# Attention heads worked in pairs on halves of the TensorE array

**Profiler page.** One profiled execution on the slowest core, in us unless ns is written; L12 is line 12 of the kernel. 1 busy time (PEld: TensorE's weight loads), 2 busy tenths in 40 slices (PEclk: granted clock), 3 DMA queues, 4 the chain that ended last, 5 costly groups with the idle time before them and its releaser, 6 DMA issues.

```text
span 1882.4 us, 21773 instructions
## 1 busy us (share of the span) xinstructions
PE 1792.6 (95%) x9216; PEld 1003.8 (53%) x9216; DVE 550.4 (29%) x1370; ACT 255.5 (14%) x592; POOL 32.3 (2%) x44
## 2 busy tenths in 40 slices
PE   5999999888999999999999899999999989998997
PEld 2454544655777777777666665443444333433442
DVE  2305756543322244210224753221101010101012
ACT  3121132221000000000022321100101000100010
POOL 0001000000000000000010000000000000000000
PEclk8999989889999999999979789999999989998999
DMA  9221522134665588553302019999999999999996
GB/s 349 98 78 44 198 105 89 46 106 155 225 201 179 175 274 296 194 179 101 124 32 81 1 45 333 322 335 378 389 389 393 390 393 389 393 387 394 388 394 256
DMA packets 227089, 437.46 MB, mean 232 GB/s; under 512 B 9640, under 2 KB 79656, under 8 KB 226856
## 3 DMA queue, kind: packets, MB, share of 16 engines
q1 hardware_dynamic: 226984, 435.99, 64.1%
HBM read 434.92 MB, written 1.05 MB: 232 GB/s over the span
## 4 chain that ended last, share of the span: by engine, by line
PE 86%; DVE 5%; SPq 3%; DMA 3%; issue 1%; ACT 1%; POOL 0%; POOLq 0%; DVEq 0%; ACTq 0%
PE bank L1206 16%; PE bank L1094 15%; PE bank L556 11%; PE bank L1219 8%; PE bank L1150 7%; PE bank L1101 5%; PE bank L671 3%; SPq L1420 3%; PE bank L1157 2%; PE bank L852 2%; PE bank L689 2%; DMA mem<-in_moe_w_down 1%; PE bank L592 1%; PE bank L874 1%; DVE mem L1830 1%; PE bank L1191 1%
## 5 line engine op out<-in xcount | busy, mean ns | idle before, releaser
L1094 PE MATMUL bank<-mem,X 128*64 128x512 f32 (+1 forms) x1536 | 320.4, 564 | 0.7 <-issue 0.7
L1206 PE MATMUL bank<-mem 128*128 128x256 f32 x1408 | 313.2, 381 | 1.5 <-ACT mem L1521 1.5
L1206 PEld LDWEIGHTS bank<-mem 128*128 128x128 f32 x1408 | 267.7, 191 | 50.8 <-issue 14.3
L556 PE MATMUL bank<-mem 128*128 128x512 f32 (+1 forms) x592 | 218.5, 526 | 8.0 <-DVE mem L2224 4.2
L1094 PEld LDWEIGHTS bank<-mem,X 128*64 128x64 f32 x1536 | 105.2, 138 | 179.7 <-issue 172.3
L1521 ACT ACTIVATE mem<-bank 128x512 f32<-128x512 f32 (+3 forms) x208 | 96.4, 479 | 738.7 <-PE bank L1206 446.7
L556 PEld LDWEIGHTS bank<-mem 128*128 128x128 f32 x592 | 115.3, 198 | 103.9 <-issue 96.9
L1830 DVE TENSOR_TENSOR GATE<-GATE,bank 128x256 f32<-128x256 f32 (+1 forms) x72 | 23.9, 359 | 479.7 <-ACT GATE L1521 479.7
L1219 PE MATMUL bank<-mem 128*128 128x512 f32 x352 | 158.1, 592 | 0.0
L1150 PE MATMUL bank<-mem,GATE 128*64 128x512 f32 x640 | 144.5, 593 | 0.0
L1521 ACT ACTIVATE GATE<-bank 128x256 f32<-128x256 f32 (+2 forms) x120 | 41.2, 371 | 531.0 <-PE bank L1094 369.9
(11 more groups left out here) (242 smaller groups left out, 1432.4 us busy)
## 6 DMA issues: line engine op xcount, KB each, us to landing
mem<-in_moe_w_gate SPq DMA_DIRECT2D x80, 1024.0 KB, 15.0
mem<-in_moe_w_up SPq DMA_DIRECT2D x80, 1024.0 KB, 14.7
mem<-in_moe_w_down SPq DMA_DIRECT2D x40, 2048.0 KB, 16.5
mem<-in_w_ada SPq DMA_DIRECT2D x24, 1024.0 KB, 5.7
mem<-in_w_ada SPq DMA_DIRECT2D x10, 2048.0 KB, 7.9
mem<-in_ffn_w_gate SPq DMA_DIRECT2D x20, 1024.0 KB, 5.5
mem<-in_ffn_w_up SPq DMA_DIRECT2D x20, 1024.0 KB, 8.3
mem<-in_ffn_w_down SPq DMA_DIRECT2D x20, 1024.0 KB, 10.0
```

The source lines that it names most:

```text
L556: last = mm(o, lhsT(k), rhs(k), start=(k == 0), stop=(k == KD - 1))
L1094: last = mm(o[64 * h:64 * h + 64, 0:n], xe[:, k, 0:64], gu[:, k, :, n // 2 * h:n // 2 * h + n // 2], start=k == 0, stop=k == KD - 1)
L1206: last = mm(TILE_BANKS[n % 3][:, 256 * w:256 * w + 256], gu[:, k, w, f * P:f * P + P], ht[:, k, 256 * J:256 * J + 256], k == 0, k == KD - 1)
```

**Old kernel.**

- median of 3 runs: 1887.54 us (1879.33 to 1887.70)
- profiled execution: 1884.22 us, span 1882.4 us
- granted clock, mean: 0.957
- TensorE matmul busy: 1792.6 us (95%)
- TensorE weight loads: 1003.8 us (53%)
- VectorE busy: 550.4 us (29%)
- ScalarE busy: 255.5 us (14%)
- scores matmuls (L852): 53.5 us busy

**Task.**

```python
# one block of 128 queries; band = 384 local keys, plus 256 context keys and a sink
s_loc = jnp.where(valid, jnp.einsum('bqhgd,bkhd->bhgqk', qb, kb).astype(F32), -jnp.inf)
s_ctx = jnp.einsum('bqhgd,bkhd->bhgqk', qb, k_ctx).astype(F32)
s_snk = jnp.broadcast_to(sink[None, :, :, None, None], s_ctx.shape[:-1] + (1,))
p = jax.nn.softmax(jnp.concatenate([s_loc, s_ctx, s_snk], axis=-1), axis=-1).astype(v.dtype)
return (jnp.einsum('bhgqk,bkhd->bqhgd', p[..., :band], vb)
        + jnp.einsum('bhgqk,bkhd->bqhgd', p[..., band:-1], v_ctx))
```

**Modification.** Units are taken in the order of heads j and j+4, so the two units of a pair use the two key/value heads. The scores of a pair are issued together: the operands of head j lie in partitions 0 to 63, those of head j+4 in partitions 64 to 127, and they write different banks. The value products of a pair are issued together and turned round: the values are the weights (64 columns), the transposed exponents are streamed, and the two heads write partitions 0 to 63 and 64 to 127 of the same columns. The result is the transposed output, so once a block ScalarE copies it out (`ot`) and TensorE transposes it back (`turn_values`) before VectorE scales it. In each slot the other work comes first, then the pair's values, the turn of one unit, and the scores of the next pair. On VectorE the masks of the next pair come after the other work of the even slot; on ScalarE the exponent of unit `i+2` is last. The waits on `o_free` that later stages held are gone.

```diff
@@ -193,6 +193,7 @@
         sc = WORK[:, 2560:3584].rearrange("p (i d) -> p i d", i=2)
         pr = WORK[:, 3584:4608].rearrange("p (i d) -> p i d", i=2)
         pt = WORK[:, 4608:5632].rearrange("p (i d) -> p i d", i=2)
+        ot = [tokp[:, i, 0:512] for i in range(2)]
         rope = [y_v[:, i, 0:320] for i in range(4)]
 
         xn = y_v
@@ -482,7 +483,7 @@
             return len(blocks_out(layer)) // 2
 
         def units(layer):
-            return [(b, h) for b in blocks_out(layer) for h in range(HEADS)]
+            return [(b, j + GROUP * g) for b in blocks_out(layer) for j in range(GROUP) for g in range(KV_HEADS)]
 
         def keys_of(b):
             return (0, NTOK) if b < 2 else (SEQ, NTOK)
@@ -512,7 +513,11 @@
 
         def att_norm_at(layer, b):
 
-            return min(8 * b + 10, 8 * len(blocks_out(layer)))
+            return min(8 * b + 10, 8 * len(blocks_out(layer)) + 1)
+
+        def values_out_at(b):
+
+            return 8 * b + 8
 
         def y_told_at(layer, b):
 
@@ -838,46 +843,71 @@
                 V.drained()
                 us = units(layer)
                 turned = {}
+
+                def scores(n):
+
+                    two = []
+                    for u in (n, n + 1):
+                        two.append((u, V.open()))
+                    for u, o in two:
+                        b, h = us[u]
+                        g, j = h // GROUP, h % GROUP
+                        lo, hi = keys_of(b)
+                        V.close(mm(o[:, 0:hi - lo], qt[64 * g:64 * g + 64, j, b * P:b * P + P],
+                                   kt[64 * g:64 * g + 64, lo:hi]))
+
+                def turn(u):
+
+                    lo, hi = keys_of(us[u][0])
+                    c.hear(p_ready)
+                    o = S.open()
+                    for x in range((hi - lo) // P):
+                        last = nc.tensor.transpose(o[:, x * P:x * P + P], pr[:, u % 2, x * P:x * P + P], ident)
+                    S.close(last)
+                    turned[u] = S.n
+
+                def values(n):
+
+                    b, j = us[n]
+                    lo, hi = keys_of(b)
+                    blocks = (hi - lo) // P
+                    pe.wait_ge(a_free, turned[n + 1])
+                    for x in range(blocks):
+                        for g in range(KV_HEADS):
+                            last = mm(O_BANKS[b % 2][64 * g:64 * g + 64, j * P:j * P + P],
+                                      tokp[:, lo // P + x, COL_V + g * HD:COL_V + g * HD + HD],
+                                      pt[:, (n + g) % 2, x * P:x * P + P], x == 0, x == blocks - 1)
+                    if j == GROUP - 1:
+                        last.then_inc(o_full, 1)
+
+                def turn_values(b):
+
+                    c.hear(o_free)
+                    o = V.open()
+                    for j in range(GROUP):
+                        last = nc.tensor.transpose(o[:, j * P:j * P + P], ot[b % 2][:, j * P:j * P + P], ident)
+                    V.close(last)
+
+                scores(0)
                 for i in range(len(us) + 2):
                     for n, t in enumerate(GATE_TILES if layer == 0 else []):
                         if i == ADA_EVERY * (n + 1):
                             ada_products(0, t)
                         if i == ADA_EVERY * (n + 1) + 1:
                             ada_sums()
-                    if i < len(us):
-                        b, h = us[i]
-                        g, j = h // GROUP, h % GROUP
-                        lo, hi = keys_of(b)
-                        o = V.open()
-                        V.close(mm(o[:, 0:hi - lo], qt[64 * g:64 * g + 64, j, b * P:b * P + P],
-                                   kt[64 * g:64 * g + 64, lo:hi]))
+                    for b in blocks_out(layer):
+                        if i == att_norm_at(layer, b):
+                            turn_values(b)
                     x_rows_out(layer, i)
-                    if 1 <= i <= len(us):
-                        b, h = us[i - 1]
-                        lo, hi = keys_of(b)
-                        c.hear(p_ready)
-                        o = S.open()
-                        for x in range((hi - lo) // P):
-                            last = nc.tensor.transpose(o[:, x * P:x * P + P], pr[:, (i - 1) % 2, x * P:x * P + P],
-                                                       ident)
-                        S.close(last)
-                        turned[i - 1] = S.n
-                    if i >= 2:
-                        b, h = us[i - 2]
-                        lo, hi = keys_of(b)
-                        g, n = h // GROUP, (hi - lo) // P
-                        pe.wait_ge(a_free, turned[i - 2])
-                        if h == 0 and b >= 2:
-                            c.hear(o_free)
-                        for x in range(n):
-                            kb = lo // P + x
-                            last = mm(O_BANKS[b % 2][:, h * HD:h * HD + HD], pt[:, (i - 2) % 2, x * P:x * P + P],
-                                      tokp[:, kb, COL_V + g * HD:COL_V + g * HD + HD], x == 0, x == n - 1)
-                        if h == HEADS - 1:
-                            last.then_inc(o_full, 1)
                     hyena(layer, i)
                     if layer == 1:
                         scan(i)
+                    if i % 2 == 0 and 2 <= i <= len(us):
+                        values(i - 2)
+                    if i < len(us):
+                        turn(i)
+                    if i % 2 == 0 and i + 2 < len(us):
+                        scores(i + 2)
 
             def turn_xbc(layer):
                 c.hear(xbc_ready, 4)
@@ -1273,11 +1302,9 @@
                 S.drained()
                 V.drained()
                 if layer == 0:
-                    c.hear(o_free, 2)
                     ffn_jobs()
                 else:
                     route()
-                    c.hear(o_free)
                     constants_times(1)
                     gather(0)
                     V.drained()
@@ -1670,27 +1697,37 @@
 
             def attention(layer):
                 us = units(layer)
+
+                def exponents(u):
+
+                    b, h = us[u]
+                    lo, hi = keys_of(b)
+                    c.hear(sc_ready)
+                    c.tell(f(pr[:, u % 2, 0:hi - lo], sc[:, u % 2, 0:hi - lo], ACT.Exp,
+                             bias=negm[:, b % 2, h:h + 1], accum_out=psumr[:, b % 2, h:h + 1]), p_ready)
+
+                exponents(0)
+                exponents(1)
                 for i in range(len(us) + 2):
                     for n, t in enumerate(GATE_TILES if layer == 0 else []):
                         if i == ADA_EVERY * (n + 1):
                             take_ada(4)
-                    if i < len(us):
-                        b, h = us[i]
-                        lo, hi = keys_of(b)
-                        c.hear(sc_ready)
-                        c.tell(f(pr[:, i % 2, 0:hi - lo], sc[:, i % 2, 0:hi - lo], ACT.Exp,
-                                 bias=negm[:, b % 2, h:h + 1], accum_out=psumr[:, b % 2, h:h + 1]), p_ready)
-                    if i in Y_TURNS[layer]:
-                        take_y(Y_TURNS[layer][i])
-                    if 1 <= i <= len(us):
-                        b, h = us[i - 1]
-                        lo, hi = keys_of(b)
-                        take_copy(pt[:, (i - 1) % 2, 0:hi - lo], lambda o: o[:, 0:hi - lo])
                     for b in blocks_out(layer):
                         if i == att_norm_at(layer, b):
                             c.hear(act_asked)
                             c.tell(f(snk, snk, ACT.Exp), act_did)
+                    if i in Y_TURNS[layer]:
+                        take_y(Y_TURNS[layer][i])
                     hyena(layer, i)
+                    for b in blocks_out(layer):
+                        if i == values_out_at(b):
+                            c.hear(o_full)
+                            c.tell(f(ot[b % 2], O_BANKS[b % 2][:, :], ACT.Copy), o_free)
+                    if i < len(us):
+                        lo, hi = keys_of(us[i][0])
+                        take_copy(pt[:, i % 2, 0:hi - lo], lambda o: o[:, 0:hi - lo])
+                    if i + 2 < len(us):
+                        exponents(i + 2)
                     for b in range(2):
                         if layer == 1 and i == SCAN_SEG[b]:
                             decays(1, b)
@@ -2165,21 +2202,28 @@
                 if layer == 0:
                     take_keys()
                 us = units(layer)
+
+                def masked(u):
+
+                    b, h = us[u]
+                    lo, hi = keys_of(b)
+                    if u >= 2:
+                        c.hear(p_ready)
+                    o = V.take()
+                    m0 = 512 * b if b < 2 else SEQ
+                    V.give(v.tensor_tensor_reduce(out=sc[:, u % 2, 0:hi - lo], in0=o[:, 0:hi - lo],
```

(34 more changed lines are left out.)

**Predicted.** The prediction took TensorE to set the pace in the attention slots. Its terms summed to 18 to 26 us less on TensorE, with a third to a half given back, for 1873 us, range 1860 to 1884.

**After the run.** Run time went down by 0.81%.

The kernel with the change takes 1864.42 us (median of 7 runs, 1861.51 to 1871.14), the kernel before 1879.33 us (median of 7, 1875.42 to 1887.70). The ratio is 0.9919, 95% interval 0.9898 to 0.9940: 15 us faster.

What follows compares the result with a forecast made beforehand.

Steps and rivals of the forecast that it cites:

- TensorE sets the pace, so time taken from it shows.: Attention slots: TensorE busy 32.73 of 33 us in layer 0, so TensorE time that goes away should mostly show.
- The size of the overlap of the scores.: Score matmuls on two row halves: 0.6 to 1.0 us off 16 pairs, about half off 8; 12 to 20 us.
- The values.: Value products turned round, two column tiles together: a pair about 1.1 us instead of 1.8; in all 14 us less.
- The added copies and transposes.: Transposing the output back: 0.66 us a set, 4 us for six blocks, plus about 2 us exposed ending each layer's attention.
- The sum.: Scores and values savings less the added transposes and copies: 18 to 26 us less on TensorE.
- A third to a half is given back, by the serial chain of maxima and exponents, above all with 256 keys.: Attention slots: emptier slots expose ScalarE's serial wait for negated maxima, 70.2 us in layer 0, returning that share.
- The other side: Attention slots: halves don't overlap, VectorE's other work delays exponents and lowers the clock; about 1893 us, chance of slower 0.07.

**Why the prediction was right, and where its steps were wrong.**

The prediction was 1873 us with a range of 1860 to 1884, faster. Measured: 1864.42 against 1879.33 us, in the range, on the forecast side. The level was taken from the first three runs of the kernel before, median 1887.5, 8 us above the median of all seven. The forecast gain was 15 us, and so is the measured one; that they are equal is luck. Both the time freed and the share given back came out larger than forecast, and the two errors cancel.

**The main cause.** TensorE limits the kernel in the attention stretches (busy 244.3 of 265.0 us before), and the change runs two heads at once on halves of its array. With both uses of the halves undone and all else of the change in place, the kernel took 1900.9 us; with them 1864.4. By ratios to the kernel before, 1.0100 against 0.9919, the halves are worth 34 us (to some 9 us). The rest of the change, working by pairs with the other work first, costs 19 us by itself. The difference is the 15 us.

- **"TensorE sets the pace, so time taken from it shows."** Right. With only the row halves of the scores kept apart the kernel was 17 us slower than after, with only the values in their old form 11 us slower, about what was counted as matmul time (20 and 10 us). It is not the whole pace, though: with 16 us of VectorE's multiplications left out and no matmul changed, the kernel before was 16 us faster too.
- **The size of the overlap of the scores.** Predicted 12 to 20 us, leaving open whether the two passes of a head would hinder it. They do not: a pair takes 1.13 us, a head alone 1.12. Start to start that is 1.04 us on 16 pairs, and about 0.6 us on the 8 pairs with 256 keys, some 22 us, above the forecast.
- **The values.** Predicted 1.1 us a pair in place of 1.8, and 14 us in all. The old pair was 1.68 us by the rows (2 x 0.84), the new one is 1.02 from start to start, and the old form put back costs 11 us, net of the copies and transposes. The size is right within the noise. Where the time went can be estimated from rows: two full-array passes of 512 columns take 0.86 us from start to start (lines below), so 64 columns would stream in 0.054 us, and the old passes lie 0.105 us apart. Streaming did not set their pace. Their weight loads are the likely cause, 192 ns each (median) against 137 for half as many columns, but no run shows it. On the other hand 128 columns take 0.107 us, and 16 such passes one after another would take 1.7 us, no less than the old pair. By this estimate turning the product round gains nothing without the two column tiles running at once. No run has the one without the other.

```profile
323.26 1.02 PE L1002 MATMUL bank<-mem 128*128 128x512 f32 x2
324.12 1.02 PE L1001 MATMUL bank<-mem 128*128 128x512 f32 x2
```

- **The added copies and transposes.** Predicted 0.66 us a block for the transposes, measured 0.60 to 0.66. At the end of each layer, predicted 2 us exposed, measured a wait of 0.70 us and the transposes, some 1.2 us.
- **The sum.** Predicted 18 to 26 us less on TensorE. The busy time of the two stretches fell by 38.4 us, and the halves are worth 34 us in time. The terms above make up some 31 of it; the rest fits the clock, granted at 0.90 and 0.82 in the two stretches against 0.89 and 0.79.
- **"A third to a half is given back, by the serial chain of maxima and exponents, above all with 256 keys."** More is given back (19 of 34 us), and the path was wrong. Of 22 us more idle time of TensorE, its waits for ScalarE make 2 (6.7 to 8.4 us), its waits for VectorE 19 (14.0 to 33.3). Between 235 and 385 us ScalarE's own waits for the maxima fell from 70.2 to 31.9 us, while those for TensorE's transposes rose from 16.2 to 39.5. The longest new waits stand in front of the other work: in layer 1 up to 5.5 us ahead of the hyena's inverse transforms and 4.3 us ahead of a scan product, both for VectorE, against 0.4 and 1.9 before. Nor is it above all with 256 keys: from the first transposes of those heads to the end of layer 0's stretch it is 79.9 us before (from 329.73), 79.1 with both halves undone (from 339.64) and 74.4 after (from 326.96), so the rest of the change cost nothing there; its loss lies among the heads with 512 keys.
- **What this loss is.** Not VectorE's hyena multiplications as such: with 32 of these operations left out the two stretches shrank by 15.0 us without the change and by 16.3 us with it. By the medians most of it is the pairing. With the halves undone and the old order inside a slot, the pairs alone made the kernel 0.64% slower (0.44 to 0.84), 12 us. In the profiled execution of that kernel layer 0's stretch was 17.0 us longer than before and layer 1's 6.1 shorter, with the clock at 0.90 there against 0.79, so the loss is not one of each slot alike. The 4.3 us wait ahead of the scan product goes with the order: with VectorE's work whole, a wait of 4.3 to 4.5 us stands there in each kernel with the other work first, the halves undone or not, and none longer than 1.9 us in those with the old order. Which part of the pairing does it, the two masks in a row, the scores a pair ahead or the late exponents, was not tried separately and stays open.
- **The other side: "VectorE's other work, now ahead of the next masks, holds up the exponents."** It did the opposite. With the order inside a slot undone and the halves kept, the kernel was at 1.0003 of before, 16 us slower than after. The other work is what TensorE does while mask, exponent and copy of the next head run. Without it TensorE stood 4.2 us for the first exponents of layer 1 alone. The prediction took the order for a risk and gave it no gain. It decides whether the whole change pays 0 or 15 us: the halves are worth 34 us with the other work first, and 11 us with the old order (1.0064 with pairs alone, 1.0003 with pairs and halves). Without the halves the new order brings nothing: 1.0100 against 1.0064.

**The clock.** Waits of TensorE cost more than their length. The kernel after, by windows in layer 1: the stretch behind the 4.31 us wait, a full stretch, the 5.5 us wait, and what follows it:

```profile
1063.50:1068.00 4.50, 4.47 (x26) 4.13 (x28) 3.65 (x11) 0.00 (x0) 0.00 (x0) 0.50 0.01 4
1068.00:1071.50 3.50, 3.50 (x14) 1.38 (x10) 0.10 (x2) 0.60 (x1) 0.00 (x0) 0.50 0.00 0
1071.50:1086.30 14.80, 14.80 (x98) 10.86 (x96) 10.96 (x33) 7.20 (x18) 1.36 (x2) 0.99 0.00 0
1086.30:1091.80 5.50, 0.02 (x1) 0.00 (x0) 5.22 (x15) 2.00 (x5) 0.00 (x0) 0.74 0.00 0
1091.80:1096.50 4.70, 4.64 (x24) 3.46 (x24) 1.15 (x4) 0.00 (x0) 0.00 (x0) 0.57 0.00 0
```

A granted clock of 0.50 is the lower level, 1.2 GHz, and 0.99 the upper, 2.4 GHz. For 8 us behind the first wait TensorE ran at half speed, which is 4 us lost on top of the 4.31. Part 1 of "TensorE: Matmul & The Clock Gate" in the Trainium skill describes two levels, set by how busy TensorE has lately been; the trace agrees in that both drops follow a wait.

**What to carry to other kernels.**

Where matmuls use half of the array's rows or columns and TensorE is the limit, pair those whose operands already lie in different partition halves, and issue them next to each other: the second is nearly free. A product whose weights are wider than what it streams can be turned round, if the narrower weights then let two of them run at once. Then look at the order again, because freed time is kept only if TensorE has independent work between making an operand's input and needing the result; here that order was worth 16 us, as much as the whole gain, and nothing without the halves. Judge such a change with each part undone by itself, as a large gain and a large loss can sit behind a small sum.

**What the runs showed of the hardware.**

Two float32 matmuls on different row halves overlap wholly even when just one pair is issued (1.13 us for four passes of 512 columns, 1.12 for two), and so do their passes: no trace of the second head waiting for the first head's second pass.

Going from the full array to row halves costs about 0.1 us. Four transposes followed by other full-array work hold TensorE for 0.43 to 0.50 us (1080.30 to 1080.73 in the kernel after), followed by row-half scores 0.58 to 0.59 us (303.70 to 304.29). In the kernel before, a head's eight value passes hold it for 0.84 us with full-array work behind them and 0.93 with row-half scores behind them (1102.68 to 1103.62). The Trainium skill, "TensorEngine Tiling (Array Packing)", Key Properties, says that changing the tiling mode drains TensorE; the trace agrees in that the change has a cost, these 0.1 us.

Removing 16 us of VectorE work (550.4 to 534.0 busy) from the kernel before, where TensorE waited 1.9 us for it in front of the transforms, made the two stretches 15 us shorter, 9 of them as faster matmuls. Short waits weigh through the clock: in the kernel before, a wait of 1.94 us was followed by 9.5 us at a granted clock of 0.50, the lower level (1077.5 to 1087 us), and one of 2.02 us by 14 us at 0.53 (1107 to 1121). With that VectorE work left out, both waits shrank below 0.5 us, and layer 1's stretch ran at 0.85 in place of 0.79.
